# Gathers that take their token numbers from the list, the first two issued a stage earlier

**Profile.** How to read it: one execution, slowest core, us unless ns; L and a number is a source line. 1 busy time by engine, 2 the same in 40 slices (tenths; PEclk the granted TensorE clock), 3 DMA queues, 4 the chain that set the end, 5 groups by cost and what they waited for, 6 DMA issues and landing times. The chain is left out here.

```text
span 1745.1 us, 44963 instructions
## 1 busy us (share of the span) xinstructions
PE 1625.8 (93%) x19154; PEld 1239.5 (71%) x19154; DVE 1127.0 (65%) x1892; ACT 824.6 (47%) x1337; POOL 262.2 (15%) x287
## 2 busy tenths in 40 slices
PE   5999999998999699999978996999999999999995
PEld 4677777787664599999966875667766776677662
DVE  5458888865666366666756665666665666566755
ACT  5336666622444344454433213555555555555543
POOL 0020000001000344555420001001100100010003
PEclk9999999999999899999988996999999999999997
DMA  5214546334234246555543156899999999999927
GB/s 178 85 72 114 153 117 162 98 119 193 73 111 181 81 158 191 190 165 191 174 154 113 69 193 256 322 387 371 386 388 376 380 387 389 369 380 395 382 85 301
DMA packets 159441, 387.92 MB, mean 222 GB/s; under 512 B 67719, under 2 KB 115207, under 8 KB 144872
## 3 DMA queue, kind: packets, MB, share of 16 engines
q1 hardware_dynamic: 146664, 340.39, 53.5%
q0 software_dynamic: 8064, 29.36, 4.3%
q10 hardware_dynamic: 4608, 16.78, 2.4%
HBM read 294.75 MB, written 56.10 MB: 201 GB/s over the span
## 5 line engine op out<-in xcount | busy, mean ns | idle before, releaser
L2509 DVE TENSOR_TENSOR e_rl<-proj,e_rh 128x1024 fp32r<-128x1024 f32 x256 | 306.8, 1223 | 116.4 <-ACT e_rh L2446 115.9
L2446 ACT ACTIVATE e_rh<-proj 128x1024 fp32r<-128x1024 f32 x256 | 263.7, 1057 | 70.9 <-PE e_ph L52 49.7
L2427 PE MATMUL e_py<-mix,proj 128*128 128x512 f32 x512 | 225.0, 592 | 0.7 <-issue 0.7
L52 PE MATMUL e_ph<-e_rh,e_xh 128*128 128x512 f32 x512 | 219.7, 429 | 2.8 <-DVE e_xl L2516 2.6
L52 PE MATMUL e_ph<-e_rh,e_xl 128*128 128x512 f32 x512 | 201.8, 394 | 0.0
L52 PE MATMUL e_ph<-e_rl,e_xh 128*128 128x512 f32 x512 | 200.7, 392 | 0.0
L52 PE MATMUL a_b<-a_xh,a_wh 128*128 128x512 f32 x432 | 177.6, 411 | 5.7 <-DVE a_wl L592 3.2
L2427 PEld LDWEIGHTS e_py<-mix,proj 128*128 128x128 f32 x512 | 97.0, 190 | 110.7 <-issue 108.1
L52 PE MATMUL a_b<-a_xh,a_wl 128*128 128x512 f32 x432 | 169.6, 393 | 0.0
L52 PE MATMUL a_b<-a_xl,a_wh 128*128 128x512 f32 x432 | 169.5, 392 | 0.0
L1843 ACT ACTIVATE s_th<-s_lv 128x512 f32<-128x512 f32 x128 | 69.9, 598 | 104.1 <-PE s_lv L1590 90.5
(11 more groups left out here) (400 smaller groups left out, 3314.6 us busy)
## 6 DMA issues: line engine op xcount, KB each, us to landing
proj<-in_moe_w SPq DMA_DIRECT2D x64, 2048.0 KB, 15.7
mix<-in_moe_w SPq DMA_DIRECT2D x32, 2048.0 KB, 9.2
proj<-scan_operands SPq DMA_DIRECT2D x64, 320.0 KB, 4.1
expert_rows<-e_yo ACTq DMA_DIRECT2D x32, 512.0 KB, 11.6
proj<-in_w_in SPq DMA_DIRECT2D x27, 512.0 KB, 3.9
proj<-proj SPq DMA_DIRECT2D x16, 768.0 KB, 4.0
s_rec<-proj SPq DMA_DIRECT2D x16, 768.0 KB, 5.4
scan_operands<-late SPq DMA_DIRECT2D x40, 256.0 KB, 2.6
```

The source lines that it names most:

```text
L52: m = e.matmul(out, lhs[a], rhs[b], start=first and n == 0, stop=last and n == 2)
L2427: m = e.matmul(py[h][:, :], at[:, k, :], w2[j][:, k, h * HALF:(h + 1) * HALF], start=(k == 0), stop=(k == KF - 1))
L2446: e.activation(rh[s % RING][:, :], piece(j, s), ACT.Copy).then_inc(high, 1)
L2509: e.tensor_tensor(rl[s % RING][:, :], piece(j, s), rh[s % RING][:, :].bitcast(F32), ALU.subtract).then_inc(low, 1)
```

**Timings so far.**

| what | value |
|---|---|
| time, median of 3 (lowest to highest) | 1749.57 us (1749.25 to 1751.06) |
| span of the profiled execution, first to last instruction | 1745.1 us |
| mean granted TensorE clock | 0.969 |
| PE busy | 1625.8 us (93%) |
| VectorE (DVE) busy | 1127.0 us (65%) |
| ScalarE (ACT) busy | 824.6 us (47%) |
| GpSimd (POOL) busy | 262.2 us (15%) |
| copies of a column before a gather (L2378) | 30, 5.5 us busy in all |
| gathers of the expert stage (L2380) waiting for that copy | 30, 8.1 us in all |
| low part of the first expert's rows on VectorE (L2516), start, us | 1074.38, 1.29 |
| first product of the expert stage on TensorE (L52), start | 1075.72 |

**Computes.**

```python
def hier_moe(h, wg, bg, we, be, w1, w3, w2):
    g_sel = jnp.argmax(g_logits, axis=-1)                 # one of 4 groups
    ...
    top_val, top_idx = lax.top_k(e_logits, MOE_TOPK)      # 2 of its 8 experts
    gate = g_prob * jax.nn.softmax(top_val, axis=-1)
    expert = g_sel[:, None] * MOE_PER_GROUP + top_idx
    ...
    def expert_block(args):
        tok, wt, e = args
        xb = h_pad[tok]
        yb = (jax.nn.silu(xb @ w1[e]) * (xb @ w3[e])) @ w2[e]
        return yb * wt[:, None].astype(yb.dtype)
    ...
x = x + hier_moe(h, ...)
return rmsnorm(x, norm_f_g)
```

**Change tried.** The copies into `idx` go away in both stages, and with them the semaphore `idx_ready`: each gather names a column of `ids` as its offsets. The gathers of experts 0 and 1 move from the head of the expert stage to the end of GpSimd's list in the output stage, behind the waits for the stored rows and the kept list. The starting credit of 2 on `x_used` is replaced by a lower count in the wait. One `idx` tile is left, for the blocks beyond the 32 experts.

```diff
--- before.py
+++ after.py
@@ -2029,7 +2029,8 @@
                 e.wait_ge(h2_stored, 16 * NT)
                 e.wait_ge(ids_kept, 1)
                 for j in range(2):
-                    e.tensor_copy(S.idx[j][:, :], S.ids[:, j:j + 1]).then_inc(S.idx_ready, 1)
+                    e.indirect_dma_start(xg[j], None, S.h2d,
+                                         bass.IndirectOffsetOnAxis(ap=S.ids[:, j:j + 1], axis=0)).then_inc(S.x_in[j], 16)
 
             @block.tensor
             def _(e):
@@ -2321,7 +2322,7 @@
         ph = [ps(f"e_ph{j}", [P, FF]) for j in range(2)]
         pa = ps("e_pa", [P, KF, P])
         py = [ps(f"e_py{j}", [P, HALF]) for j in range(2)]
-        idx_ready, x_in, x_used = S.idx_ready, S.x_in, sem("e_x_used")
+        x_in, x_used = S.x_in, sem("e_x_used")
         turned, x_high, x_low, silu, act_ready = sem("e_turned"), sem("e_x_high"), sem("e_x_low"), sem("e_silu"), sem("e_act_ready")
         a_turned, a_kept, y_kept = sem("e_a_turned"), sem("e_a_kept"), sem("e_y_kept")
         high, low, used, down_done = sem("e_high"), sem("e_low"), sem("e_used"), sem("e_down_done")
@@ -2366,21 +2367,10 @@
 
             @block.gpsimd
             def _(e):
-                for j in range(2):
-                    e.wait_ge(idx_ready, j + 1)
-                    e.indirect_dma_start(xg[j], None, S.h2d,
-                                         bass.IndirectOffsetOnAxis(ap=idx[j][:, :], axis=0)).then_inc(x_in[j], 16)
-                e.sem_inc(x_used, 2)
-
-                def gather(j, b, n, half_n):
-
-                    e.wait_ge(x_used, n + 1)
-                    e.tensor_copy(idx[j][:, :], S.ids[:, ds(b, 1)]).then_inc(idx_ready, 1)
-                    e.wait_ge(idx_ready, n + 1)
-                    e.indirect_dma_start(xg[j], None, S.h2d,
-                                         bass.IndirectOffsetOnAxis(ap=idx[j][:, :], axis=0)).then_inc(x_in[j], 16)
                 for n in range(2, EXPERTS):
-                    gather(n % 2, n, n, n // 2)
+                    e.wait_ge(x_used, n - 1)
+                    e.indirect_dma_start(xg[n % 2], None, S.h2d,
+                                         bass.IndirectOffsetOnAxis(ap=S.ids[:, n:n + 1], axis=0)).then_inc(x_in[n % 2], 16)
                 e.wait_ge(x_in[0], NP * 16)
                 e.wait_ge(x_in[1], NP * 16)
 
@@ -2679,11 +2669,11 @@
             def _(e):
                 def body(b):
                     e.wait_ge(f_st, b * 16 + 16)
-                    e.tensor_copy(idx[0][:, :], S.ids[:, ds(b + EXPERTS, 1)]).then_inc(f_idx, 1)
+                    e.tensor_copy(idx[:, :], S.ids[:, ds(b + EXPERTS, 1)]).then_inc(f_idx, 1)
                     e.wait_ge(f_idx, b + 1)
                     e.sem_inc(stepped, 1)
                     e.indirect_dma_start(xg[0], None, S.h2d,
-                                         bass.IndirectOffsetOnAxis(ap=idx[0][:, :], axis=0)).then_inc(f_x, 16)
+                                         bass.IndirectOffsetOnAxis(ap=idx[:, :], axis=0)).then_inc(f_x, 16)
                 beyond(e, body)
 
             @block.tensor
@@ -2895,14 +2885,14 @@
         S.total = sb("total", [P, EXPERTS])
         S.gmax, S.top = sb("gmax", [P, NT]), sb("top", [P, 2, NT])
         S.token, S.iota = sb("token", [P, NT]), sb("iota", [P, P])
-        S.idx = [sb(f"idx{j}", [P, 1], U32) for j in range(2)]
+        S.idx = sb("idx", [P, 1], U32)
         S.over = sb("over", [P, OVER + 1], I32)
         with semaphores(nc, ctx, S) as sem:
             S.wo_in = [sem(f"s_wo_in{j}") for j in range(KD // 2)]
             rwkv_scan(nc, A, S, sem)
         with semaphores(nc, ctx, S) as sem:
             w_in = [[sem(f"w{m}_in_{j}") for m in (1, 3, 2)] for j in range(2)]
-            S.idx_ready, S.x_in = sem("e_idx_ready"), [sem("e_x_in0", True), sem("e_x_in1", True)]
+            S.x_in = [sem("e_x_in0", True), sem("e_x_in1", True)]
             output_and_router(nc, A, S, sem, w_in)
             experts(nc, A, S, sem, w_in)
         with semaphores(nc, ctx, S) as sem:
```

**Forecast.** The prediction took TensorE to bound the expert stage: nothing from the steady gathers, and at the boundary an earlier gather against a later opening, net gain 0.1 us. It forecast 1749.2 us, range 1747.3 to 1751.4.

**After the run.** Run time stayed within half a per cent, up by 0.34%.

The changed kernel took 1755.09 us (median of 12 runs, 1752.82 to 1758.75) against 1749.12 us for the kernel before, run beside it (median of 12, 1746.04 to 1753.19). The ratio is 1.0034, with an interval of 1.0025 to 1.0043: the change costs about 6 us, and 4.4 to 7.5 us by the interval (1749 us times 0.0025 and 0.0043).

The account below looks back on a forecast made before the run.

Parts of the forecast that it names:

- TensorE sets the expert stage, and the copies saved there bring nothing: Expert stage, 1100 to 1600 us: TensorE busy 500.00 of 500.00 us, so releasing the 30 steady gathers sooner should bring nothing.
- The step in between: Steady gathers of the expert stage: GpSimd loses copies and waits behind them, 13.6 us in all, 0.45 us each.
- The first gather lands 2.0 us earlier: Boundary to the expert stage: the first gather, begun at 1064.62 instead of 1066.62, lands 2.0 us earlier, near 1069.2.
- The stage opens 2.36 us later, by the issue of two gathers on GpSimd: End of output stage: GpSimd, last to the meeting, issues gathers for 2.66 us against 0.30 us of copies; opening 2.36 us later.
- Without a wait at the stage's end, up to 2.0 us to gain: End of output stage: if it does not wait for the gathers, the gain is up to 2.0 us, 0.11%.
- The waits trade places, and the first product moves by 0.1 us: Boundary: after splits and low part, TensorE's first product comes at about 1075.6 against 1075.72; gain 0.1 us.
- The slow side, 1753.5 us by a late opening and a slow clock: Stage opens 2.4 us later, weights asked for later, TensorE longer at half clock: near 1753.5 us; slower given chance 0.03.

**Why the prediction was wrong.**

The forecast was 1749.2 us, no change, with the first product of the expert stage 0.1 us earlier. Taken from the 1749.57 us of the kernel before, that 0.1 us gives 1749.5; the other 0.3 us had no term. The kernel took 1755.09 us against 1749.12, 0.34% more (0.25 to 0.43%).

**The main cause.** The output stage's block ends with a drain in which GpSimd waits for the DMAs that it has issued, and the other engines wait there for GpSimd. With two gathers begun just ahead of that end, the expert stage opened 8.0 us after the start of the cast of the token list instead of 1.85 us, and the first product came 3.5 us later (14.96 against 11.45 us, and 14.97 against 11.39 us when both kernels were profiled again). With only that drain left out of the changed kernel, the stage opened after 1.71 us, the first product came after 10.09 us, and the kernel took 1752.07 us, 0.10% over the kernel before (0.04% under to 0.23% over). With only the move made, copies kept, the stage opened after 8.81 us and the kernel took 1753.9 us, 0.17% over the kernel before (0.05 to 0.30%).

**TensorE sets the expert stage, and the copies saved there bring nothing.** Right. TensorE is busy all of 1100 to 1600 us before and after, and with the gathers reading the list directly but issued in the expert stage as before, the kernel took 1750.30 us against 1750.32 us. The step in between was mis-sized: 0.45 us of GpSimd was to be saved for each expert, and nothing is. The turn of one expert's rows and the gather that follows it, in the kernel before and then with the direct reading alone:

```profile
1084.08 1.04 PE L2393 MATMUL e_tp<-ident,proj 128*128 128x128 f32 x8
...
1085.69 1.75 POOL L2380 DMA_INDIRECT proj<-h_rows,idx  x1 [0.27 <-POOL idx L2378]
```

```profile
1085.90 1.04 PE L2383 MATMUL e_tp<-ident,proj 128*128 128x128 f32 x8
...
1087.27 1.96 POOL L2372 DMA_INDIRECT proj<-h_rows,ids  x1 [9.65 <-ACTq L2440]
```

From the start of the turn, the gather started after 1.61 us and starts after 1.37 us, but it lasts 1.96 us instead of 1.75 and so ends after 3.33 us against 3.36. The medians of the 30 steady gathers are 1.96 and 1.74 us.

**The first gather lands 2.0 us earlier.** Mis-sized: it was 1.3 us. The forecast let the gather start where the copy had started, 0.35 us after the start of the cast. It starts 1.03 us after it, against 2.35 us before (1066.62 - 1064.27). The landing then takes 4.6 us, as forecast.

**The stage opens 2.36 us later, by the issue of two gathers on GpSimd.** This is the step that failed. The forecast charged the end of the stage with the issue of the gathers (2.66 us, less 0.30 us of copies) and had no term for their landing. The direction was right and the event wrong. The issue ended at 1071.90, the second gather landed near 1075.5, and ScalarE began at 1076.58. The delay was 6.1 us (7.99 less 1.85), not 2.36. With the two gathers moved and their copies kept, the landing took 5.1 us instead of 4.6, and the opening came 6.22 us after the start of the second gather instead of 5.65: it went with the landing. The changed kernel without the drain shows what the issue alone would have cost: nothing, since ScalarE began 0.64 us before the second gather's issue did. The profile of the kernel before held a hint that was passed over: GpSimd had 0.30 us of copies behind it, yet 1.2 us passed before ScalarE went on. With the drain left out of the kernel before, ScalarE went on 1.0 us sooner: that much was the drain of an engine with none of these gathers in flight.

The Trainium skill, "DMA: Bandwidth & Descriptors", section "SWDGE vs HWDGE vs iDMA", states that DMAs issued from GpSimd get their descriptors from software on GpSimd, and those issued from SyncE or ScalarE from hardware. The trace agrees as far as it shows this: each gather keeps GpSimd busy for about 1.0 us at the boundary. The drain at the block's end did not wait for SyncE's DMA, as the kernel before shows. SyncE issued the last weight matrix ahead of the block's end at 1056.04, and it took 12.5 us to land (the timeline of SyncE, and the DMA view of 1050 to 1062 us with KB and us to landing).

```profile
1056.04 0.43 SPq L2301 DMA_DIRECT2D mix<-in_moe_w  x1
```

```profile
mix<-in_moe_w SPq DMA_DIRECT2D x1, 2048.0 KB, 12.5
```

It landed near 1068.5, and the stage had opened at 1066.12.

**Without a wait at the stage's end, up to 2.0 us to gain.** Mis-sized too. With the drain left out of the changed kernel the first product came 1.4 us earlier than before (10.09 against 11.45 us), and 1.0 us of that comes without the early gathers: with the drain left out of the kernel before it came after 10.40 us. The early gathers brought 0.3 us.

**The waits trade places, and the first product moves by 0.1 us.** The chain behind the opening was forecast correctly and only its start was wrong. Four splits on ScalarE take 3.90 us, four on VectorE 4.63 us from 1.08 us later, then 1.28 us for the low part of the rows, and the first product comes 6.97 us after the opening. Before, with the first gather still to be waited for, it came 9.60 us after the opening (1075.72 less 1066.12). So 6.1 us of later opening less 2.6 us of wait that fell away gives the 3.5 us.

**The slow side, 1753.5 us by a late opening and a slow clock.** This side was given a chance of 0.03, and the kernel ended 1.6 us beyond its time. Of its parts the late opening came true; later weights and a slow clock cost nothing that the traces show. The next weights were asked for 6.1 us later, 13.73 us after the cast against 7.60 us. SyncE's rows, before and then after:

```profile
1071.87 0.33 SPq L2301 DMA_DIRECT2D proj<-in_moe_w  x1
```

```profile
1082.32 0.33 SPq L2302 DMA_DIRECT2D proj<-in_moe_w  x1
```

TensorE did not wait for them: in each kernel it was busy for 49.99 of the 50 us behind the first product. The clock was no part of the delay on average. The granted clock was 0.51 from 1082 to 1087 in the kernel after and 0.53 from 1076 to 1082 in the kernel before, the lower of its two levels (1.2 of 2.4 GHz), each time behind a stretch in which TensorE was mostly idle. From the first product on, half rate (a product's row lasts 0.63 us, and 0.39 or 0.40 us at full rate) lasted 3.2 and 4.9 us in the two profiles of the kernel after, and 5.7 and 2.7 us in the two of the kernel before: 4.0 against 4.2 us on average.

**What the sum leaves.** From the cast to the end the changed kernel took 684.4 and 686.3 us, the kernel before 680.8 and 680.6: 4.7 us on average, of which 3.5 stand at the first product. This lies inside the interval of the timed difference, 4.4 to 7.5 us. The other 1.1 us of the traces has no single place: about 0.5 us stands between the first product and the last group of products of the expert stage (which starts at 1689.00 and 1695.59 before, 613.3 and 612.0 us behind the first product, and at 1696.25 and 1692.99 after, 612.7 and 613.5 us behind it), and 0.7 us between there and the end (56.1 and 57.2 us before, 56.8 and 57.9 us after). Each is less than the distance between two profiles of one kernel. Taken from the timed difference, 0.9 to 4.0 us are left, and whether that is scatter or a further cost stays open. The changed kernel without the drain does not settle it: by its first product it should be 1.4 us faster than the kernel before, and it took from 0.7 us less to 4.0 us more.

**What to carry to other kernels.**

Before a DMA is moved ahead of a stage's end, look at what that end waits for: here a gather that GpSimd had in flight held TensorE, ScalarE and VectorE until about 1 us after it had landed, while a load of SyncE's did not. An early start pays only if the transfer lands before the meeting point, or if the meeting point does not drain that engine. To see it in a trace, ask whether an engine that needs nothing of the DMA (here ScalarE) also begins only after the landing.

**What the runs showed that was not expected.**

- GpSimd's drain at the end of the output stage cost 1.0 us in the kernel before, with no gather in flight (0.84 against 1.85 us from the cast to the first split).
- With the drain left out, the early gathers brought only 0.3 us: 10.09 us from the cast to the first product against 10.40 us without them.
- A steady gather that takes its offsets from a column of the list lasts 1.96 us on GpSimd, against 1.75 us from a tile of one column (medians of 30: 1.96 and 1.74 us), which takes back the copy that it saves. At the boundary the two kinds are alike, 1.00 and 1.02 us.
- The stretch ahead of the change moves by 8 us between two profiles of one kernel: the list is cast at 1064.27 in one and at 1072.24 in the other. Half of it comes in the first 100 us, where the granted clock was 0.98 and 0.88. Two single profiles are compared only from a common event onward.
